# In the split item of a mixture of experts, the third weight sum becomes the second, two products swap places, and the upper rows' weight load gets an earlier gate

### What does this kernel compute?

```python
topv, topi = lax.top_k(hf @ w_router + b_router, TOP_K)     # 4 experts of 32 per token
gates = jax.nn.softmax(topv, axis=-1)
...
def expert_block(args):
    e, tok, gt = args
    xb = hf[tok]
    g = xb @ w_gate[e] + b_gate[e]                 # (128, 1024) @ (1024, 1024)
    u = xb @ w_up[e] + b_up[e]
    g = jnp.minimum(g, SWIGLU_LIMIT)
    u = jnp.clip(u, -SWIGLU_LIMIT, SWIGLU_LIMIT)
    act = (u + 1.0) * (g * jax.nn.sigmoid(g * SWIGLU_ALPHA))
    y = act @ w_down[e] + b_down[e]
    return y * gt[:, None].astype(y.dtype)
```

### Which lines change?

T3 is made right after T1, into the other slot, from B22 and B12. T2 is then made in T1's slot once T1's product is done, and T4 goes into T3's slot, from B21 and T2. TensorE takes T3's product ahead of T2's. VectorE does the gating of unit 0 and the first part of T4 ahead of the wait for T2's product; the second part of T4 stays behind that wait. The load of the next expert's upper rows waits for four parts of weight sums (T1, T3) instead of six, and for the first product instead of the second.

```diff
@@ load queue
                 sp.wait_ge(s_k03, last + 1)
-                sp.wait_ge(s_wts, 8 * n + (WTS0 - 2))
+                sp.wait_ge(s_wts, 8 * n + (WTS0 - 4))
                 for m in range(2):
                     load_gu(m, 0, bass.ds(e, 1))
@@ VectorE
-                to, a, b = ((0, b12, b11), (1, b22, sums[:, 0, :, ks, :]), (0, b22, b12), (1, b21, sums[:, 1, :, ks, :]))[n]
+                to, a, b = ((0, b12, b11), (1, b22, b12), (0, b22, sums[:, 0, :, ks, :]), (1, b21, sums[:, 0, :, ks, :]))[n]
...
                 dve.wait_ge(s_wk[1], 32 * e + 32)
-                dve.wait_ge(s_wts, 8 * n + (WTS0 + 2))
                 weight_sum(1, 0)
                 weight_sum(1, 1)
...
                 find_places(j, chain, kind)
+                gated(j, 0)
+                dve.wait_ge(s_gu, UNIT * j + 2)
+                dve.wait_ge(s_wts, 8 * n + (WTS0 + 6))
+                weight_sum(3, 0)
                 dve.wait_ge(s_prod, 3 * n + 3)
                 dve.tensor_tensor(kept[:, 2], first_bank, kept[:, 0], ALU.add).then_inc(s_u, 1)
                 dve.wait_ge(s_kept, 2 * n + 2)
                 dve.wait_ge(s_u, 7 * n + (UNIT0 + 2))
                 dve.tensor_tensor(kept[:, 1], kept[:, 1], kept[:, 2], ALU.add).then_inc(s_u, 1)
-                weight_sum(3, 0)
-                dve.wait_ge(s_gu, UNIT * j + 2)
                 dve.wait_ge(s_u, 7 * n + (UNIT0 + 3))
                 dve.tensor_tensor(halves[:, 1], unit_bank(1), kept[:, 1], ALU.add).then_inc(s_u, 1)
                 dve.tensor_tensor(kept[:, 0], unit_bank(1), kept[:, 2], ALU.add).then_inc(s_u, 1)
                 weight_sum(3, 1)
-                gated(j, 0)
                 dve.wait_ge(s_gu, UNIT * j + 3)
@@ TensorE
+                        if c == 0 and k == 0:
+                            mm.then_inc(s_k03, 1)
...
-                summed(0, 1, s1, True, False).then_inc(s_k03, 1)
+                summed(0, 1, s1, True, False)
...
+                pe.wait_ge(s_tok, 4 * n + (TOK0 + 2))
+                summed(1, 2, s3, True, True).then_inc(s_gu, 1)
+
                 pe.wait_ge(s_tok, 4 * n + (TOK0 + 3))
                 pe.wait_ge(s_kept, 2 * n + 1)
-                summed(1, 0, s2, True, True).then_inc(s_prod, 1)
-
-                pe.wait_ge(s_tok, 4 * n + (TOK0 + 2))
-                summed(2, 2, s3, True, True).then_inc(s_gu, 1)
+                summed(2, 0, s2, True, True).then_inc(s_prod, 1)
```

### What does the profiler show before the change?

The page is one execution under the profiler, slowest core; times in us unless marked ns, Lnnn a source line. Parts: engine busy times, 40 slices in busy tenths (PEclk is TensorE's granted clock), DMA queues, the critical chain, the costliest instruction groups (busy, mean ns, idle before and its releaser), DMA issues.

```text
span 2147.9 us, 35425 instructions
## 1 busy us (share of the span) xinstructions
PE 2075.1 (97%) x11374; PEld 905.7 (42%) x11375; DVE 1229.4 (57%) x2403; ACT 646.2 (30%) x1252; POOL 563.6 (26%) x513
## 2 busy tenths in 40 slices
PE   8999999995999999999999999999999999999997
PEld 6547677453333343333333333433333333344343
DVE  3322898586665465367354626626643586566753
ACT  2000888122232332222233222322223122233332
POOL 3181124223231222122132222221222123132223
PEclk9999999996999999999999999999999999999998
DMA  8010200228658877768969786785989868777774
GB/s 308 14 37 16 106 1 1 64 104 320 224 195 308 288 254 257 259 238 294 327 222 355 264 315 220 248 299 182 325 298 376 329 223 293 253 259 257 253 259 190
DMA packets 151912, 485.23 MB, mean 226 GB/s; under 512 B 20288, under 2 KB 37973, under 8 KB 151310
## 3 DMA queue, kind: packets, MB, share of 16 engines
q1 hardware_dynamic: 116192, 444.81, 54.9%
q0 software_dynamic: 33792, 34.66, 8.4%
q10 hardware_dynamic: 1874, 5.02, 0.6%
HBM read 461.26 MB, written 43.09 MB: 235 GB/s over the span
## 4 chain that ended last, share of the span: by engine, by line
PE 91%; DMA 3%; DVE 3%; issue 1%; POOL 0%; DVEq 0%; ACT 0%; ACTq 0%; SPq 0%; POOLq 0%
PE psum L2289 25%; PE psum L2318 15%; PE psum L2058 14%; PE psum L1730 7%; PE psum L1836 4%; PE psum L2104 4%; PE psum L1869 3%; PE psum L1829 3%; PE psum L1726 2%; PE psum L2015 2%; PE psum L2045 2%; DMA weights<-in_w_up 2%; PE psum L2116 1%; PE psum L2313 1%; PE psum L1878 1%
## 5 line engine op out<-in xcount | busy, mean ns | idle before, releaser
L786 POOL DMA_INDIRECT residual_rows<-work x184 | 331.1, 1800 | 536.0 <-ACT work L1007 482.2
L2289 PE MATMUL psum<-x,work 128*64 128x512 f32 x1472 | 330.2, 596 | 1.9 <-DVE work L1566 1.9
L2318 PE MATMUL psum<-weights,work 128*128 128x512 f32 x736 | 325.4, 595 | 0.0
L2058 PE MATMUL psum<-weights,work 128*64 128x512 f32 (+2 forms) x1536 | 299.1, 595 | 0.6
L1559 DVE TENSOR_TENSOR x<-weights 128x2048 f32<-128x2048 f32 x92 | 206.7, 2289 | 108.9 <-PE psum L2296 58.9
L2289 PE MATMUL psum<-weights,work 128*64 128x512 f32 x1104 | 254.5, 603 | 7.8 <-DMA weights<-in_w_up 4.1
L732 POOL DMA_INDIRECT work<-normed_rows,work x47 | 52.3, 1112 | 666.5 <-PE psum L2015 503.5
L1559 DVE TENSOR_TENSOR x<-weights,x 128x2048 f32<-128x2048 f32 x92 | 208.2, 2284 | 6.2 <-DMA weights<-in_w_up 6.2
L2318 PEld LDWEIGHTS psum<-weights,work 128*128 128x128 f32 x736 | 136.1, 190 | 155.3 <-issue 154.0
L1416 DVE SCALAR_TENSOR_TENSOR work<-psum,work 128x4 f32<-128x4 f32 x47 | 7.4, 158 | 311.9 <-PE psum L2010 311.9
L2289 PEld LDWEIGHTS psum<-x,work 128*64 128x64 f32 x1472 | 101.3, 137 | 194.9 <-issue 190.1
(11 more groups left out here) (308 smaller groups left out, 2627.6 us busy)
## 6 DMA issues: line engine op xcount, KB each, us to landing
weights<-in_w_gate SPq DMA_DIRECT2D x64, 2048.0 KB
weights<-in_w_up SPq DMA_DIRECT2D x64, 2048.0 KB
weights<-in_w_down SPq DMA_DIRECT2D x64, 2048.0 KB
residual_rows<-x SPq DMA_DIRECT2D x9, 512.0 KB, 2.9
normed_rows<-work ACTq DMA_DIRECT2D x9, 512.0 KB, 2.7
x<-in_x SPq DMA_DIRECT2D x8, 512.0 KB, 9.3
weights<-in_w_in SPq DMA_DIRECT2D x16, 256.0 KB, 8.7
weights<-in_w_in SPq DMA_DIRECT2D x8, 512.0 KB, 11.7
```

Source lines behind the costliest of these rows:

```text
L786: pl.indirect_dma_start(acc_d[:, :], bass.IndirectOffsetOnAxis(dest[:, b:b + 1], 0), yrow[:, b * BLK:(b + 1) * BLK], None, bounds_check=UN ...
L2058: mm = pe.matmul(out.rearrange("p (m n) -> p m n", m=2), xT[:, k, lo:lo + cols], wgu[:, :, k, blk * BLK:(blk + 1) * BLK], start=(k == 0), ...
L2289: mm = pe.matmul(out, tokens[:, k, :], weights[:, :, k, g * BLK:(g + 1) * BLK], start=start and k == 0, stop=ends and k == 3)
L2318: mm = pe.matmul(bank(4 + h), actT[:, k, :], wdn[:, k, h * HALF:(h + 1) * HALF], start=False, stop=(k == DT - 1))
```

### How long did it take before?

| | |
|---|---|
| median of 3 runs | 2149.7 us (2149.12 to 2150.03) |
| profiled execution: time, span | 2149.78 us, 2147.9 us |
| TensorE (PE) busy | 2075.1 us, 97% of the span |
| VectorE (DVE) busy | 1229.4 us, 57% |
| chain that ended last, by engine | PE 91%, DMA 3%, DVE 3%, issue 1% |
| TensorE's waits for weight loads after 450 us | 6.3, 4.1 and 3.0 us at three lines |
| TensorE's waits for weight sums (L1559) after 450 us | none listed |
| the load queue's waits, L522 for weight sums (L1559) | 125.8 us in 23 waits |
| weight sums: four parts per split item of each of two forms | 2289 ns and 2284 ns for one part |

### What happened to the run time?

Run time stayed within half a per cent, up by 0.23%.

The changed kernel takes 2155.18 us (median of 22 runs, 2149.05 to 2158.17) where the kernel before takes 2149.23 us in its 22 runs beside them: a ratio of 1.0023, 95% interval 1.0016 to 1.0029. It is slower by some 5 to 6 us. The profiled execution's span went from 2147.9 to 2154.7 us, and VectorE's share of the chain that ended last rose from 3% to 10%, while TensorE's fell from 91% to 82%.

A forecast was written before the change was run, and what follows sets the result against it. The prediction took TensorE, busy 97% of the span, as the bound; VectorE's later end of unit 2 costs it 0.3 us in each of 23 items, about 7 us, giving 2156 us, range 2151 to 2160 us.

The forecast's parts named there:

- a delay of VectorE's chain of 0.3 us per item: In each of 23 split items, the chain reaches the transposes' wait some 0.3 us later; TensorE loses about 7 us.
- T2's product one product later: In the split item, the addition behind T2's product would start near 1124.2 us instead of 1120.74; two products took 7.09 us.
- four additions and one weight sum: On VectorE behind that addition: four additions of 0.6 to 0.7 us and one weight sum of 2.2, about 4.85 us.
- the gatings unchanged: On VectorE behind the addition for unit 2: gating 1 and 2 follow unchanged, so the 0.3 us delay remains.
- The addition for unit 2: On VectorE in the split item: it would start near 1129.05 us instead of 1128.74 us.
- the gating of unit 0, moved ahead: On VectorE: it and T4's first part fit into idle time ahead, yet the chain is still some 0.3 us later.
- the earlier load would bring little: Load of the upper rows: going earlier buys little; the next item begins long after they have landed.
- the rows behind the upper ones hold the load back: Load queue: those rows wait for T4's second part, ending over a microsecond later, and the down weights for TensorE's down product.
- The rival that the prediction named: Load some 5 us earlier relieves later short items' waits (13.4 us), unit 2 not delayed: near 2145 us; chance of faster 0.08.
- 9.0 us in 26 cases: Ahead of the transposes: TensorE's waits for unit 2's gating over the run, so nearly all 23 split items have one.
- 1132.25 us: At the transposes in the split item: when TensorE resumes just behind unit 2's gating, in the kernel before.

### Why was the prediction right?

- The main cause: in each of the 23 split items TensorE's transposes wait for VectorE to gate unit 2, and the change ends that gating 0.29 us later. TensorE's own idle time behind it went from 1.6 us in 2 waits to 7.0 us in 23. 23 times 0.29 us is 6.7 us; the span of the profiled execution grew by 6.8 us, the median by 5.95 us. The stretch from the first transpose to the next work of TensorE, summed over the 23 items, grew from 22.3 to 28.4 us; in 22 of them it went from some 0.91 to 1.20 us, and in one, which also waits for its weights, it shrank by 0.2 us. Moving four small row-number operations of VectorE from ahead of that gating to behind it took the changed kernel from 2155.18 to 2146.06 us and the kernel before from 2149.62 to 2144.96 us: the two orders came within 1.1 us of each other.

- The prediction added up a delay of VectorE's chain of 0.3 us per item (T2's product one product later, then four additions and one weight sum, then the gatings unchanged), and each term held. T2's product, one product later, let its addition start 3.42 us later against the item's start (forecast 3.5). The four additions and the weight sum behind it took 4.86 us, from 1126.99 to 1131.85 us (forecast 4.85). The addition for unit 2 came 0.28 us later (forecast 0.31), and everything behind it followed unchanged. The Trainium skill, page "VectorE: DVE Perf Modes", section "The TRN2 errata", states 691 and 2291 ns for float32 additions of two tensors with 512 and 2048 elements; the trace agrees, with 0.69 us for the additions and a mean of 2287 ns for the weight sums, which are subtractions.

- Why the gating of unit 0, moved ahead, did not help: with T2's product where it was in the kernel before, it does. Taken alone into the kernel before it gave 2145.89 us instead of 2149.62 us, since it used VectorE's idle time and left about 1.1 us less work on VectorE ahead of unit 2. The swap puts T2's product 3.4 us later. The first part of T4 (2.2 us) also leaves the chain behind it, but 1.07 us and 2.2 us together are 0.15 us less than the 3.42 us; another 0.13 us is the distance of two additions that now follow and need one another, 0.73 us from start to start instead of 0.6. The sum is the 0.28 us by which the addition for unit 2 came later. With the load's gate put back and the swap kept, the kernel took 2156.41 us.

- That the earlier load would bring little was right. The prediction let the rows behind the upper ones hold the load back. The upper rows' gate opened over 5 us earlier (in the item looked at, T3 was done 6.4 us behind its start instead of 12.0 us), but the rows behind them wait for T4's second part: the load queue's wait for weight sums at that place went from 207.1 to 379.7 us, and in one item the transfers stood still for a full 4 us. Putting the gate back moved the time from 2155.18 to 2156.41 us, within what the runs scatter. The rival that the prediction named, that the load relieves 13.4 us of waits for weights in later short items, did not come about: the waits at the same three lines came to 15.5 us. The rival was also misread, since 4.1 of the 13.4 us lie at the products of a split item; only 9.3 us are in short items. The longest of those waits, 6.3 us in the kernel before, was for rows whose transfer the work of a later item, not a split one, let go at 1163.7 us and that landed 18.7 us later; the changed part of the gate counts weight sums, which only split items make, and has no part in that, and the wait was 6.4 us with the change.

- One reading was loose. The prediction gave 9.0 us in 26 cases as TensorE's waits ahead of the transposes; that figure adds TensorE's waits (1.6 us in 2) and those of its weight loads (7.5 us in 24), and a weight load's wait isn't all lost time: in the item shown it was 0.22 us in the kernel before and 0.52 us in the changed one. The time at which the prediction let TensorE resume, 1132.25 us, is that of a weight load. The loss is seen in the stretch from the first transpose to the work behind: 0.71 us without a wait, 0.91 us in the kernel before, 1.21 us in the changed one. The kernel before lost 0.2 us there with TensorE shown as busy (six transposes took 1.08 us instead of 0.88 us). The Trainium skill, page "Perfetto Trace Analysis", section "Identifying the Most-Contended Engine", states that TensorE's busy share is not a good measure of how close a kernel is to its bound, because pipelined instructions look smaller in the trace. These rows agree that the share misleads, but the other way: here a wait was counted as busy time.

- What stays open is whether the two orders are equal once the wait is gone: 2146.06 and 2144.96 us lie closer than the intervals can separate.

### What carries over to other kernels?

On an engine that is busy 97% of the span, look for the one place per turn where it resumes just behind another engine's operation, and count what the change does to that operation's end; here 0.3 us of VectorE, 23 times, was nearly the whole result. A product that feeds a long chain on another engine belongs early, and one whose result is only stored or added late can come after it. Small operations that nobody waits for (here row numbers for a later gather) belong behind the operation that the bound engine waits for: that move alone gave 4.7 us to the old kernel and 9.1 us to the changed one. The load that was let go earlier gained nothing here, while the next load in its queue still waited for a later event.

### What did the runs show of the hardware that was not expected?

The time of one and the same kernel scatters with the mean clock that TensorE was granted over the run. The kernel before took a median of 2150.1 us in the 17 runs at 0.982 to 0.984 and 2145.1 us in the 4 runs at 0.988 or more. The changed kernel took 2156.83 us in 8 runs and 2149.83 us in 8 runs at the same clocks. That is as much as the change itself; at equal clock the two kernels differ by 6.7 and 4.7 us, though these runs come from two sessions. At 0.982 to 0.984 alone the row numbers behind unit 2's gating are worth 3.8 us to the kernel before (2146.29 us in 5 runs) and 9.5 us to the changed one (2147.36 us in 7 runs), and unit 0's gating ahead of T2's product is worth 3.2 us (2146.92 us in 6 runs): the findings stand, and the two smaller gains are somewhat smaller.

The labels of idle time can mislead. The weight loads' idle time put down to unit 2's gating was 15.3 us in 19 waits in the changed kernel with the row numbers late, although TensorE itself waited there 0.4 us in all: with the gating done first, ordinary pauses of 0.8 us, listed as "issue" in the kernel before and in the changed one, carry its name. The two variants of the kernel before in which the gating ends early show the same, some 20 us in 24 waits each.
